# A hybrid trunk of four layers: the mLSTM gates and the first head's projections inside the second projection

### What does this kernel compute?

```python
def _mlstm_mixer(h, C0, n0, m0, w_in, conv_w, conv_b, wq, wk, wv, w_ig, b_ig, w_fg, b_fg, out_g, skip, w_out):
    xm, z = jnp.split(h @ w_in, 2, axis=-1)                # 1024 -> 2048 and 2048
    xc = jax.nn.silu(_conv_centred(xm, conv_w, conv_b))
    q = _headwise(xc, wq)                                  # blocks of 4 x 4
    k = _headwise(xc, wk)
    v = _headwise(xm, wv)
    gin = jnp.concatenate([q, k, v], axis=-1)
    ipre = (jnp.einsum('btc,dch->dbht', gin, w_ig) + b_ig[:, None, :, None]).astype(F32)
    lf = jax.nn.log_sigmoid((jnp.einsum('btc,dch->dbht', gin, w_fg) + b_fg[:, None, :, None]).astype(F32))
    ...
    # four heads, two directions: chunkwise scan with the gates ipre and lf
    ...
    y = ((hn + skip * xc) * jax.nn.silu(z)) @ w_out
```

### Which lines change?

In both mLSTM layers the projection `z` is cut into three: its first two chunks as `z` (8 tiles), its third as `z2` (4 tiles) and its fourth as `z3` (4 tiles). The gates and the first head's queries, keys and values come behind the first half, the transposes of the rows to columns between `z2` and `z3`. In layer 0 the fifth modulation chunk is used ahead of `z2` and the sixth behind `z3`. ScalarE takes the convolution's Silu in the loop that copies `xm`, and moves the first head's queries ahead of the gates' second and third tile.

```diff
@@ plan
-            phases += [("xm", l, 4, 16)] + (mod(0, 4, 5) if l == 0 else [])
-            phases += [("z", l, 4, 16), ("gate", l, 0, 3), ("pre", l, 0, 4), ("cols", l, 0, 1)]
+            phases += [("xm", l, 4, 16), ("z", l, 2, 8), ("gate", l, 0, 3), ("pre", l, 0, 4)]
+            phases += (mod(0, 4) if l == 0 else []) + [("z2", l, 1, 4), ("cols", l, 0, 1), ("z3", l, 1, 4)]
+            phases += mod(0, 5) if l == 0 else []
@@ TensorE, mlstm
-                if l == 0:
-                    mod_part(0, 4)
-                    mod_part(0, 5)
-                linear("z", l, 4, KD, 4, h3, W)
+                linear("z", l, 2, KD, 4, h3, W)
...
                 ins.then_inc(acc_ready, 1)
+                queries_keys(l, 0, 0)
                 moved(pe, t)
                 pe.wait_ge(gsel_ready, ia + 1)
                 for kind in range(2):
                     mm(bank(tile("gate", l, 1 + kind))[0:64, 0:TC], gsel[:, seg(64 * kind, 64)], grow, True, True
                        ).then_inc(acc_ready, 1)
-                queries_keys(l, 0, 0)
                 values(l, 0)
                 queries_keys(l, 0, 1)
                 context_keys(l, 0)
+                if l == 0:
+                    mod_part(0, 4)
+                linear("z2", l, 1, KD, 4, h3, W)
 
                 pe.wait_ge(rows_ready, ia + 1)
                 pe.wait_ge(rows_exp, ia + 1)
                 transposes(tile("cols", l, 0),
...
+                linear("z3", l, 1, KD, 4, h3, W)
+                if l == 0:
+                    mod_part(0, 5)
                 for h in range(AH):
                     head(l, h)
@@ ScalarE, mlstm
-                pair_loop(tile("xm", l), AT_, lambda it, e, ps: nc.scalar.copy(
-                    xm[:, bass.ds(it * (2 * (W + 2)) + (e * (W + 2) + 1), W)], ps[:, 0:W]))
-                if l == 0:
-                    mod_part(0, 4)
-                    mod_part(0, 5)
-
-                t0 = tile("z", l)
+                t0 = tile("xm", l)
                 with act.Fori(0, AT_ // 2) as it:
                     for e in range(2):
                         act.wait_ge(acc_ready, it * 2 + (t0 + e + 1))
-                        nc.scalar.activation(z[:, bass.ds(it * (2 * W) + e * W, W)], acc[(t0 + e) % 2][:, 0:W],
-                                             ACT.Silu).then_inc(acc_moved[(t0 + e) % 2], 1)
+                        nc.scalar.copy(xm[:, bass.ds(it * (2 * (W + 2)) + (e * (W + 2) + 1), W)],
+                                       acc[(t0 + e) % 2][:, 0:W]).then_inc(acc_moved[(t0 + e) % 2], 1)
                         act.wait_ge(conv_step, it * 6 + 3 * (AT_ * ia + e + 1))
                         tmp = xc[:, bass.ds(it * (2 * W) + e * W, W)]
                         nc.scalar.activation(tmp, tmp, ACT.Silu).then_inc(xc_ready, 1)
+
+                pair_loop(tile("z", l), 8, lambda it, e, ps: nc.scalar.activation(
+                    z[:, bass.ds(it * (2 * W) + e * W, W)], ps[:, 0:W], ACT.Silu))
+
+                def gates(name, k0):
+                    for e in range(4):
+                        move(tile(name, l, e), z3[:, k0 + e, :], lambda ps: ps[:, 0:W], ACT.Silu)
...
                 move(tile("gate", l, 0), grow[:, P:TC], lambda ps: ps[:, LAT:W])
+                queries_keys(l, 0, 0)
                 move(tile("gate", l, 1), r_ig, lambda ps: ps[0:64, 0:TC], ACT.Identity, bias=rowp[:, ia:ia + 1])
...
                 link(nc.scalar.activation(r_t, r_x, ACT.Abs))
+                values(l, 0)
+                queries_keys(l, 0, 1)
                 link(nc.scalar.activation(r_t, r_t, ACT.Exp, scale=-1.0))
                 nc.scalar.activation(r_t, r_t, ACT.Ln, bias=1.0).then_inc(lse_ready, 1)
-                queries_keys(l, 0, 0)
-                values(l, 0)
-                queries_keys(l, 0, 1)
                 context_keys(l, 0)
+                if l == 0:
+                    mod_part(0, 4)
+                gates("z2", 8)
                 act.wait_ge(rows_ready, ia + 1)
                 nc.scalar.activation(r_fl[:, :], r_b[:, :], ACT.Exp, scale=-1.0)
                 nc.scalar.activation(r_ws[:, 0:P], r_ws[:, 0:P], ACT.Exp).then_inc(rows_exp, 1)
                 move(tile("cols", l), cols[:, :], lambda ps: ps[:, 0:256])
+                gates("z3", 12)
+                if l == 0:
+                    mod_part(0, 5)
+                nc.scalar.preload_act_table(ACT.Exp)
                 for h in range(AH):
@@ VectorE, mlstm
                 conv(l)
+                block_diagonal(l, 0)
+                gate_rows(l)
                 if l == 0:
                     link(mod_bias(0, 2 * KD, 3 * KD))
-                block_diagonal(l, 0)
-                gate_rows(l)
```

More of the change, by code:

```diff
@@ L491, in _ @@
                     stream("xm", l, 4, i["a_w_in"][j, :, 0:AI], 512, KD)
+                    wz = i["a_w_in"][j, :, AI:2 * AI]
+                    stream("z", l, 2, wz[:, 0:2 * 512], 512, KD)
                     if l == 0:
-                        for n in range(4, MOD_CHUNKS):
-                            mod_chunk(0, n)
-                    stream("z", l, 4, i["a_w_in"][j, :, AI:2 * AI], 512, KD)
+                        mod_chunk(0, 4)
+                    stream("z2", l, 1, wz[:, 2 * 512:3 * 512], 512, KD)
+                    stream("z3", l, 1, wz[:, 3 * 512:4 * 512], 512, KD)
+                    if l == 0:
+                        mod_chunk(0, 5)
                     for h in range(AH):
```

### Where does the old version spend its time?

One profiled execution on the slowest core, in us unless ns is written; L12 is line 12 of the kernel. 1 busy time (PEld: TensorE's weight loads), 2 busy tenths in 40 slices (PEclk: granted clock), 3 DMA queues, 4 the chain that ended last, 5 costly groups with the idle time before them and its releaser, 6 DMA issues.

```text
span 1694.4 us, 16218 instructions
## 1 busy us (share of the span) xinstructions
PE 1533.7 (91%) x6277; PEld 881.3 (52%) x6277; DVE 590.8 (35%) x1006; ACT 453.6 (27%) x816; POOL 157.5 (9%) x158
## 2 busy tenths in 40 slices
PE   3898998999989899977798999899799997999898
PEld 2454554544545554555555545565455554455355
DVE  0432102655620201447512055371534006555500
ACT  2210235333400114244202122471211235433100
POOL 1000001101100100035005400000100001111000
PEclk9899998999999999988899999999899998999999
DMA  5423322545513321236027222372222241332230
GB/s 192 160 100 120 128 99 63 172 144 169 149 52 101 126 99 50 99 127 246 1 68 207 100 99 64 110 251 98 62 95 104 100 92 57 100 77 88 84 99 38
DMA packets 97891, 185.97 MB, mean 110 GB/s; under 512 B 6144, under 2 KB 22880, under 8 KB 97824
## 3 DMA queue, kind: packets, MB, share of 16 engines
q1 hardware_dynamic: 88568, 158.41, 29.1%
q0 software_dynamic: 8640, 26.46, 4.9%
q10 hardware_dynamic: 616, 0.16, 0.1%
HBM read 164.47 MB, written 20.54 MB: 109 GB/s over the span
## 4 chain that ended last, share of the span: by engine, by line
PE 82%; DVE 10%; ACT 3%; issue 2%; SPq 1%; DMA 1%; DVEq 0%; ACTq 0%
PE acc L543 65%; PE mix L543 15%; PE acc L608 1%; DMA ring<-in_w_mod 1%; DVE dx L1686 1%; PE mix L980 1%; DVE rd L1587 1%; DVE fqk L1722 1%; DVE mix L1426 1%; DVE hT L1617 1%; SPq L479 1%; ACT ak L1136 1%; DVE rstd L1733 0%; DVE xc L1625 0%; DVE gat L1701 0%
## 5 line engine op out<-in xcount | busy, mean ns | idle before, releaser
L543 PE MATMUL acc<-hT,ring 128*128 128x385 f32 x1664 | 549.5, 492 | 15.8 <-DVE hT L1433 14.4
L543 PEld LDWEIGHTS acc<-hT,ring 128*128 128x128 f32 x1664 | 318.3, 192 | 244.9 <-issue 23.5
L543 PE MATMUL acc<-z,ring 128*128 128x385 f32 x512 | 171.0, 496 | 2.8 <-DVE xc L1625 1.8
L543 PEld LDWEIGHTS acc<-z,ring 128*128 128x128 f32 x512 | 98.7, 194 | 74.7 <-issue 8.4
L543 PE MATMUL mix<-ring,qs 128*128 128x512 f32 x256 | 111.9, 595 | 7.4 <-DVE qs L1589 7.4
L1445 DVE SCALAR_TENSOR_TENSOR y<-acc,modv,y 128x128 f32 x64 | 23.4, 413 | 232.2 <-PE acc L543 232.2
L543 PEld LDWEIGHTS mix<-ring,qs 128*128 128x128 f32 x256 | 48.0, 190 | 71.8 <-issue 71.8
L543 PE MATMUL acc<-ring,hT 128*128 128x512 f32 x192 | 84.8, 604 | 0.0
L1533 DVE SCALAR_TENSOR_TENSOR pm<-pm,fl 64x384 f32<-64x384 f32 x2 | 1.1, 551 | 180.4 <-ACT fl L1210 180.4
L543 PEld LDWEIGHTS acc<-ring,hT 128*128 128x128 f32 x192 | 37.1, 194 | 47.6 <-issue 47.6
L543 PE MATMUL acc<-vtok,kw 128*128 128x512 f32 x128 | 61.2, 617 | 0.4 <-ACT cst L1052 0.4
(11 more groups left out here) (301 smaller groups left out, 1899.3 us busy)
## 6 DMA issues: line engine op xcount, KB each, us to landing
ring<-in_w_mod SPq DMA_DIRECT2D x48, 1024.0 KB, 7.3
ring<-in_a_w_in SPq DMA_DIRECT2D x32, 1024.0 KB, 7.4
ring<-in_state_mlstm_C SPq DMA_DIRECT2D x64, 256.0 KB, 7.0
out_new_C<-cst POOLq DMA_DIRECT2D x32, 512.0 KB, 3.3
ring<-in_a_w_out SPq DMA_DIRECT2D x16, 1024.0 KB, 7.9
ring<-in_c_w_in SPq DMA_DIRECT2D x16, 1024.0 KB, 6.9
ring<-in_b_w_in SPq DMA_DIRECT2D x12, 1024.0 KB, 6.5
ring<-in_b_w_out SPq DMA_DIRECT2D x4, 1024.0 KB, 6.3
```

Of the source, the lines that this page charges most:

```text
L543: return nc.tensor.matmul(out, lhsT=lhsT, rhs=rhs, start=start, stop=stop)
```

### What were the times without the change?

| what | value |
|---|---|
| median of three runs | 1697.37 us |
| the profiled execution's own time | 1696.13 us |
| its span | 1694.4 us |
| TensorE matmuls busy | 1533.7 us, 91% of the span |
| VectorE busy | 590.8 us, 35% |
| ScalarE busy | 453.6 us, 27% |
| GpSimd busy | 157.5 us, 9% |
| mean granted TensorE clock | 0.959 |
| TensorE's share of the chain that ended last | 82% |

### Did it help?

Change in run time: -1.0%.

The changed kernel takes 1678.87 us (median of four runs, 1678.62 to 1680.92) where the kernel before takes 1696.74 us beside it. The ratio is 0.990 with a 95% interval of 0.9883 to 0.9917, so the change saves about 18 us. The profiled execution took 1680.92 us and spans 1679.2 us.

A forecast was written before the change was run, and what follows sets the result against it. TensorE was taken to set the end. Idle time 5 us, clock 4 and 2.5, modulation chunks 4.2, 1.7 and perhaps 2 made about 19 us; less 2, 17 us: 1680 us, range 1673 to 1689, faster 0.90.

The forecast's parts named there:

- The sum: Whole kernel: savings of about 19 us, less 2 for clock lost behind new waits, so 17 us saved, 1680 us.
- 9.2 us of idle time: TensorE's idle time: about 2.5 us less in each mLSTM layer, 5 in all, and the sixth modulation chunk's 4.23 us DMA wait.
- about 8 of clock: Clock given back: about 4 us layer 0, 2.5 layer 3, 1.7 and perhaps 2 at the chunks, less 2.
- The gates' share: Gates laid over half the second projection: idle falls about 2.5 us per layer, clock gives about 4 and 2.5 us.
- The new wait behind the third quarter: Before the columns' transposes, TensorE waits about 2.7 us for ScalarE's last Silu, Exp table load and two activations.
- The modulation chunks: Layer 0: put apart, each chunk loads under a projection; worth 4.2 and 1.7 us, perhaps 2 more of clock.
- The convolution's Silu: Between ScalarE's copies of the first projection: it fits, because a tile takes TensorE 5.2 us.
- The way to a slower kernel that the prediction named: Table loads and ScalarE's convolution wait hold up accumulator banks: 0.7 us for 32 tiles, 22 us, 1702 us; slower 0.05.
- The clock behind the new waits: Behind the waits the change brings: 2 us taken off the saving for lost clock.

### Why was the prediction right?

**The main cause.** The gain is the place of the gates, their rows and the first head's projections in the middle of the second projection, with the order of ScalarE's moves that goes with it. With these put back behind the projection the kernel takes 1698.5 us, 1.0017 of the kernel before, while the changed one takes 0.990 of it. The place does three things. In each layer TensorE's wait of 3.9 us for the first head's values (`vtok`) goes: ScalarE now moves them ahead of the gates' Exp and Ln and of the two table loads in front of these. The rows come later for it, in layer 0 8.3 us from the end of the gates' Abs to the end of their Ln where it was 3.7, and the projection's third quarter covers that. More of the work runs at the higher clock: before, the waits of 3.9 and 2.9 us stood close together, and the granted clock in layer 0 was 0.50 behind the first of them; the 2.78 us that TensorE still waits for the rows now stand between two quarters of the projection, and the clock there was 1.00 in layer 0 and 0.90 in layer 3. And in layer 0 the gates are in turn the work that covers the load of the projection's third weight chunk; without them TensorE waits 6.3 us for it. In layer 3, which has no modulation chunk, the place and the order are worth 6.2 us.

**The sum.** Forecast were 1680 us, a saving of 17; measured were 1678.87 us and about 18. In the two mLSTM layers up to the second head 16.3 us were saved: 6.9 us of idle time and 9.4 us of the same work done in less time. The prediction had 9.2 us of idle time (5 beside the 4.2 of the DMA) and about 8 of clock. So the mechanism is the forecast one, and that the total is within 1 us is in part luck: too much idle time and too little clock nearly cancel.

**The gates' share.** The prediction gave it 2.5 us of idle time in each layer and 4 and 2.5 us of clock, 11.5 in all. With the modulation chunks alone put back between the projections, layer 0 still gains 5.8 us on the kernel before up to the second head (259.5 to 253.7 us), and layer 3 gains 5.4 in the changed kernel: 11.2 us. The two parts of the change do not simply add, though: with the gates put back and the chunks left apart nothing was gained at all (499.6 us for both layers against 498.0). The new wait behind the third quarter was forecast at 2.7 us and is 2.78.

**The modulation chunks: mis-sized.** The sixth chunk's wait for its DMA, its slow matmuls and the clock behind them were forecast to go ("that is worth 4.2 and 1.7 us, and perhaps 2 more of clock"), 8 us together; this holds only gross. With the two chunks alone put back between the projections the kernel took 1682.7 us, 0.9934 of the kernel before, and layer 0 took 5.1 us longer than in the changed kernel (about 6.5 without the first two tiles, which no edit touches). About 10 us come back: 4.6 of waits, the slow sixth chunk (3.64 against 1.92 us) and the slow projection behind it. But the fifth chunk's new place brings a wait of its own, 3.05 us: the projection's next tile needs the bank in which the first head's keys stand, and ScalarE moves them out only behind two table loads and the Exp and Ln of the gates.

```profile
218.01 1.28 ACT L1221 ACT_TABLE_LOAD   x1
...
219.85 1.28 ACT L1222 ACT_TABLE_LOAD   x1
...
221.57 0.57 ACT L1060 ACTIVATE ktok<-acc 128x512 f32<-128x512 f32 x1
```

In this timeline of the changed kernel's ScalarE the keys (`ktok`) are moved at 221.57 us; TensorE had been ready since 219.2.

**The convolution's Silu: nearly right.** That the Silu between the copies "fits, because a tile takes TensorE 5.2 us" holds for all tiles but the third, which waits 1.30 us in each layer. The load of ScalarE's table at the head of the loop, 1.28 us in front of the first copy, is the cause: with the table loaded ahead of the loop the wait is 0.34 us in layer 0 and none in layer 3. The forecast missed it because the first two tiles are computed together and end at the same time, so that the third needs the first one's bank at once and not 5.2 us later. The way to a slower kernel that the prediction named, such a wait at each of 32 tiles, came at one tile of each layer. The Trainium skill, "ScalarE activation tables: per-element evaluation and per-set limits", section "Table sets in the compiler and the runtime", says that the table loads are placed block by block; the trace agrees in that each turn of the loop has a load in front of its first copy and one in front of its first Silu (87.79, 92.22, 97.47 and 101.83 us).

**The clock behind the new waits.** The prediction took 2 us off for them; 1.4 show. In layer 3 the quarter behind the 2.78 us wait took 22.4 us, in layer 0 it took 21.0. With the rows' Exp taken ahead of the third quarter's last tile (1674.81 us for the kernel) the wait and the slow quarter were gone, and layer 3 was 4.1 us shorter.

**What stays open.** ScalarE's new order of moves was not tried by itself in the old place. There TensorE must wait for the rows, and the order makes them about 4.6 us later, so it should gain nothing alone; that is an estimate from the two timelines. How the 11.7 us that layer 0 loses with the gates put back divide into the 6.3 us of DMA wait and the rest was read from the trace, not tried: no kernel had the gates behind the projection and the third chunk loaded in time. That loading the table ahead saves time in the whole kernel was not shown. The stretches are each read from one execution; the first two tiles of the first projection, which no edit touches, took from 12.0 to 13.6 us in layer 0 of the five kernels profiled after the change, so single differences are uncertain by about 1.5 us.

### What carries over to other kernels?

A short chain of small steps between engines is best laid into a long product of the engine that sets the end: here it let another engine's steps be put in an order that spares a wait of 3.9 us, and it kept the first engine at its higher clock. In this ring of two weight slots a chunk with only 1.92 us of work exposed the load beside it (waits of 4.2 and 6.3 us), so where a short chunk is put decides which load shows; moving it alone only moved the wait. Look at what ends each new wait: a move that stands behind table loads in its engine's order can hold a bank that has nothing to do with them.

### What did the runs show of the hardware?

The clock did not answer to waits of the same length in the same way each time. Behind waits of 3.05 and 2.78 us the quarters of the projection in layer 0 took 20.98 and 21.01 us in the changed kernel's profile, granted clock 1.00, and 22.68 and 23.91 us in the profile with the Silu table loaded ahead (busy time by stretch of that kernel):

```profile
222.00:243.00 21.00, 20.74 (x60) 11.59 (x58) 4.70 (x10) 1.70 (x4) 1.02 (x2) 0.94 0.11 40
243.00:246.00 3.00, 0.47 (x4) 0.50 (x4) 0.00 (x0) 2.38 (x4) 0.00 (x0) 0.86 0.66 201
246.00:270.00 24.00, 24.00 (x68) 13.75 (x67) 0.00 (x0) 3.14 (x5) 3.12 (x2) 0.87 0.17 63
```

So a wait of about 3 us cost itself alone, or itself and 1.4 to 2.9 us more; what decides it is not shown. In layer 3 the quarter behind the 2.78 us wait took 22.4 to 22.7 us in all three kernels that have this wait in this place.

Between the runs of one kernel the time goes with the mean granted clock: with the modulation chunks put back 1678.97 us at 0.968 and 1687.97 us at 0.963, with the gates put back 1693.56 us at 0.962 and 1702.14 us at 0.958. The Trainium skill, "TensorE: Matmul & The Clock Gate", section "What's actually happening", says that the point at which the clock changes varies from run to run; that fits these spreads, but no trace here shows where in a run the difference arises.

ScalarE loaded a table in front of a plain copy, 1.28 us, in each of the eight turns of a loop that copies and takes a Silu, and another in front of the Silu; with the Silu table loaded once ahead of the loop (1.28 us at 79.50) all sixteen were gone in layer 0.
